# A hybrid attention and convolution layer: k turned once and copied over, two weight pieces paired, three folding products

## The chip, the cores and the metric
One Trainium2 chip, 8 cores, one launch. Every core computes 256 of the 2048 positions. The metric is the device time of the slowest core in microseconds, as the median of several executions.

## The reference, cut
```python
xn = rms_norm(x, norm_g)                       # x (1, 2048, 1024) float32
q, k, v, g_attn, b_gate, c_gate, h_in, g_conv = split(xn @ w_in)
                                               # 512, 128, 128, 512, 512, 512, 512, 512 columns
q, k = partial_rope(q), partial_rope(k)        # first 16 of each head's 64 dims
attn = sliding_window_sink_attention(q, k, v, sinks)   # 8 q heads, 2 kv heads, window 128
y_attn = attn * silu(g_attn)
y_conv = b_gate * conv3(c_gate * h_in) * silu(g_conv)  # causal, width 3
h = x + concat(y_attn, y_conv) @ w_out
out = rms_norm(h, final_g)
```

## The kernel before
A core works on its 256 own positions and a halo of 128 ahead of them: W = 384 columns, three tiles of 128. x comes in transposed, in KT = 8 pieces of 128 features ("k 0" to "k 7"). Every float32 product is made of three products of float32r halves: each operand is split into a high half (ScalarE copies it with rounding) and a low half (VectorE subtracts), and TensorE adds high by high, high by low and low by high.

The weights are 34 items of 128x1024 (512 KB): Q0 to Q3, K, V, then G, H, C, B, A (four each: the gate of the convolution, its two inputs h and c, its factor b, and the gate of attention), and O0 to O7. "B0" in the text is such an item, or its product.

**Feed.** For each k, `feed(k)` multiplies x by the K and V columns (256) and by the Q columns (512); `split_feed(k)` on ScalarE and VectorE makes the halves, in a ring of four. SyncE loads for each k: x (192 KB), the kv weights (128 KB), the q weights (256 KB), in runs of 512 bytes. The splitting of the kv weights of k waits for `kv_in[k]`, of q for `q_in[k]`.

**Norm.** ScalarE squares x two pieces at a time (`square_x`), VectorE adds the four results into `squares[0]` (128x768, `add_squares`), and `sums` folds it over partitions with six products by a column of ones, two for each tile (line 1154). VectorE adds EPS, GpSimd raises to -1/2 (line 383), `spread_r` turns r into rows (line 1162), `copy_r` takes them out of PSUM.

**Turns.** `copy_k`, `copy_q` bring k and q by tokens to SBUF, `rotate` (VectorE, four instructions) applies the rope with a table that `turn_rope` turns (line 1145: six transposes of 16 rows, cosines and sines apart). `turn_q`, `turn_k` (lines 1179, 1172) transpose them back. k is needed on partitions 0 to 63 and again on 64 to 127, since the high and the low half of q lie on the two halves of the partitions; before, `copy_k` writes each head's 64 dims twice side by side, so six transposes of 128 columns give both. `high_k`, `low_k` split the result into `k_st` for the scores (line 1191).

**The rest.** `product(j)` is 24 matmuls of 256 or 258 columns into one of three banks in turn; item j waits until the item three before it has been taken out of its bank (`released`): B0 waits for `scale_out(H[0])`. Four units of attention (scores, softmax, `turn_p`, `values`, with GpSimd's triangles) stand among the products; the output products (line 1221) need the halves of the gated results (`high_mix`, `low_mix`, line 828), and the norm of h ends the kernel.

Every engine runs a list written out in the order of its calls, with semaphores between them: an instruction whose wait isn't met holds everything behind it on its engine. `load_w` on SyncE goes through a ring of eight raw items.

## Time and profile before

| | |
|---|---|
| median of 3 runs | 129.14 us (128.9 to 129.37) |
| the profiled execution: time, span of its slowest core | 128.4 us, 126.9 us |
| spans of the cores | 125.2 to 126.9 us |
| granted TensorE clock of the slowest core | 0.993 |
| medians of the two dies | 126.2 and 126.0 us, clock 0.993 and 0.995 |
| PE, DVE, ACT, POOL busy | 93%, 75%, 63%, 15% |

PE is TensorE, DVE VectorE, ACT ScalarE, POOL GpSimd, SP SyncE; PEld is TensorE's weight load, which overlaps PE. Times of rows are microseconds from the span's start unless marked ns. `out<-in` names the tile written and those read; "<-" in brackets names what ended the idle time ahead of an instruction. A name may stand for several uses of one buffer: `probs` also holds the rope table and q by tokens, `attn` the squares and k by tokens, `w_split` the halves of the feed.

### The profile page before, as it was taken

The numbers are of one execution on the slowest core, as the hardware profiler recorded it, in microseconds if no ns is written. First come the engines' busy times: TensorE is split into PE (matmuls) and PEld (weight loads), VectorE is DVE, ScalarE is ACT, GpSimd is POOL, SyncE is SP. The second block draws the span as 40 slices with busy tenths as digits, with TensorE's granted clock in tenths as the row PEclk, the third lists the DMA queues.
The fourth block names the chain that finished last, engine by engine and source line by source line (L and its number), as shares of the span: only waits on it lengthen the run. The fifth ranks groups of instructions, "written<-read, shape, count | busy, mean of one in ns | idle before, by whom it ended". The sixth has DMA issues, their size and how long they took to land.

```text
span 126.9 us, 2760 instructions; the slowest of 8 cores (125.2 to 126.9 us)
## 1 busy us (share of the span) xinstructions
PE 117.7 (93%) x832; PEld 110.5 (87%) x832; DVE 94.9 (75%) x181; ACT 80.2 (63%) x172; POOL 19.6 (15%) x33
## 2 busy tenths in 40 slices
PE   4976999999999999999999999999999999999920
PEld 4955888899999999999999999999998988888910
DVE  1333799940799969998997989999879999950560
ACT  4145998734999259949778779998856536202440
POOL 3000000025000000240007028252610010000110
PEclk9999999999999999999999999999999999999997
DMA  2699989899999997945189281473800000000044
GB/s 69 142 189 303 250 231 303 268 260 316 323 311 337 333 222 262 363 187 168 36 218 325 92 285 50 141 231 124 305 31 3 3 0 0 0 5 0 0 165 168
DMA packets 13199, 22.27 MB, mean 176 GB/s; under 512 B 1520, under 2 KB 8816, under 8 KB 13184
## 3 DMA queue, kind: packets, MB, share of 16 engines
q1 hardware_dynamic: 12896, 21.89, 56.7%
q10 hardware_dynamic: 288, 0.20, 0.5%
q8 instruction: 7, 0.11, 0.4%
q14 instruction: 8, 0.07, 0.2%
HBM read 21.04 MB, written 1.05 MB: 174 GB/s over the span
## 4 chain that ended last, share of the span: by engine, by line
PE 86%; DMA 6%; SPq 2%; ACT 1%; issue 1%; POOLq 0%; DVE 0%; ACTq 0%; DVEq 0%
PE ps_proj L1132 45%; PE ps_s L1221 9%; PE ps_s L1097 8%; DMA w_raw<-in_w_items 6%; PE ps_t L1221 4%; PE ps_t L1090 4%; PE ps_s L1191 3%; PE ps_o L1214 3%; PE ps_r L1221 2%; PE ps_o L1221 2%; PE ps_o L1090 2%; PE ps_t L1202 1%; PE ps_r L1154 1%; SPq L341 1%; PE ps_s L1179 1%
## 5 line engine op out<-in xcount | busy, mean ns | idle before, releaser
L1132 PE MATMUL ps_proj<-x_hi,w_split 128*128 128x256 f32 (+1 forms) x320 | 59.8, 284 | 0.0
L1132 PEld LDWEIGHTS ps_proj<-x_hi,w_split 128*128 128x128 f32 x320 | 50.3, 190 | 0.2
L1132 PE MATMUL ps_proj<-x_lo,w_split 128*128 128x256 f32 (+1 forms) x160 | 45.2, 282 | 0.0
L697 DVE TENSOR_TENSOR w_split<-w_raw,w_split 128x1024 fp32r<-128x1024 f32 x28 | 33.6, 1222 | 3.4 <-ACT w_split L444 3.4
L444 ACT ACTIVATE w_split<-w_raw 128x1024 fp32r<-128x1024 f32 x28 | 29.1, 1066 | 4.0 <-PE ps_r L1221 2.0
L1132 PEld LDWEIGHTS ps_proj<-x_lo,w_split 128*128 128x128 f32 x160 | 30.4, 190 | 0.1
L1097 PE MATMUL ps_s<-w_split,x_hi 128*128 128x512 f32 x32 | 10.2, 400 | 1.5 <-ACT w_split L436 1.5
L390 POOL TENSOR_TENSOR x<-x,r_all 128x256 f32<-128x256 f32 x4 | 3.8, 950 | 37.3 <-DVE x L797 37.3
L1221 PE MATMUL ps_s<-w_split,mix_hi 128*128 128x512 f32 x32 | 9.2, 393 | 0.0
L692 DVE TENSOR_TENSOR w_split<-w_raw,w_split 128x512 fp32r<-128x512 f32 x8 | 5.5, 691 | 4.0 <-ACT w_split L436 3.9
L436 ACT ACTIVATE w_split<-w_raw 128x512 fp32r<-128x512 f32 x8 | 5.1, 632 | 4.9 <-DMA w_raw<-in_w_items 4.8
L1090 PEld LDWEIGHTS ps_t<-w_split,x_hi 128*128 128x128 f32 x32 | 5.6, 188 | 1.9 <-issue 1.1
L1097 PEld LDWEIGHTS ps_s<-w_split,x_hi 128*128 128x128 f32 x32 | 5.1, 188 | 2.1 <-issue 1.9
L1090 PE MATMUL ps_t<-w_split,x_hi 128*128 128x256 f32 x32 | 6.6, 289 | 0.3 <-ACT w_split L434 0.3
L514 ACT ACTIVATE probs<-probs,inv 128x128 f32<-128x128 f32 x16 | 5.1, 393 | 2.0 <-DVE inv L864 2.0
L1221 PEld LDWEIGHTS ps_s<-w_split,mix_hi 128*128 128x128 f32 x32 | 5.6, 188 | 0.9
L506 ACT ACTIVATE probs<-probs,neg_max 128x128 f32<-128x128 f32 x16 | 6.2, 389 | 0.2 <-DVE neg_max L851 0.2
L1082 PE MATMUL ps_proj<-k_st 128*128 128x384 f32 x13 | 4.3, 514 | 1.8 <-DVE k_st L895 1.8
L1221 PE MATMUL ps_t<-w_split,mix_hi 128*128 128x512 f32 x16 | 5.8, 392 | 0.0
L383 POOL TENSOR_TENSOR r<-mean_eps,minus_half 128x3 f32<-128x3 f32 x1 | 1.7, 1745 | 25.6 <-DVE mean_eps L708 25.6
L429 ACT ACTIVATE x_hi<-x,g_in 128x384 fp32r<-128x384 f32 x8 | 4.9, 608 | 1.3 <-DMA g_in<-in_g_in_t 1.3
L547 ACT ACTIVATE mix_hi<-x 128x256 fp32r<-128x256 f32 x8 | 3.2, 411 | 3.8 <-DVE x L814 3.6
(143 smaller groups left out, 212.1 us busy)
## 6 DMA issues: line engine op xcount, KB each, us to landing
w_raw<-in_w_items SPq DMA_DIRECT2D x28, 512.0 KB, 6.6
w_raw<-in_w_items SPq DMA_DIRECT2D x8, 256.0 KB, 6.7
x<-in_x_t SPq DMA_DIRECT2D x8, 192.0 KB, 6.1
w_raw<-in_w_items SPq DMA_DIRECT2D x8, 128.0 KB, 5.8
h<-in_x_own SPq DMA_DIRECT2D x1, 1024.0 KB, 8.6
x<-in_g_final SPq DMA_DIRECT2D x1, 512.0 KB, 6.3
out<-h SPq DMA_DIRECT2D x2, 256.0 KB, 2.1
out<-h SPq DMA_DIRECT2D x1, 320.0 KB, 2.5
```

What stands on the lines that cost most here:

```text
L429: act.activation(x_hi[:, k], x[:, k], ACT.Copy, scale=g_in[:, k:k + 1]).then_inc(x_hi_done, 1)
L436: act.activation(feed_split[:, k % RING, 0, 0:QC], feed_raw[:, k, 0:QC], ACT.Copy).then_inc(q_hi_done, 1)
L444: act.activation(w_split[:, split_slot(j), 0], w_raw[:, j % RAW], ACT.Copy).then_inc(w_hi, 1)
L506: act.activation(probs[:, un % 2, i], probs[:, un % 2, i], ACT.Exp, bias=neg_max[:, un, i:i + 1], scale=SCALE, accum_out=row_sum[:, un, i: ...
L514: ins = act.activation(probs[:, un % 2, i], probs[:, un % 2, i], ACT.Copy, scale=inv[:, un, i:i + 1])
L692: dve.tensor_tensor(feed_split[:, k % RING, 1, 0:QC], feed_raw[:, k, 0:QC], feed_split[:, k % RING, 0, 0:QC].bitcast(F32), ALU.subtract).t ...
L697: dve.tensor_tensor(w_split[:, split_slot(j), 1], w_raw[:, j % RAW], w_split[:, split_slot(j), 0].bitcast(F32), ALU.subtract).then_inc(w_l ...
L1082: pe.matmul(ps_proj[0][:, 0:W], k_st[:, 0, 0:P], k_st[:, 0], start=True, stop=True)
L1090: mm = pe.matmul(kv_bank[t], (x_hi, x_lo)[v][:, k, t * P:(t + 1) * P], hl[:, w, QC:], start=k == 0 and first and t != 1, stop=last and w == 1,
L1097: mm = pe.matmul(q_bank[b], (x_hi, x_lo)[v][:, k, (1 + b) * P:(2 + b) * P], hl[:, w, 0:QC], start=k == 0 and first, stop=last and w == 1)
L1132: mm = pe.matmul(bank(j), w_split[:, split_slot(j), w, k * P:(k + 1) * P], (x_hi, x_lo)[v][:, k, W - n:], start=k == 0 and i == 0, stop=k ...
L1221: return pe.matmul(ps_out[i], (mix_hi, mix_lo)[v][:, ITEMS[j][1], b * P:(b + 1) * P], w_split[:, split_slot(j), w, c0:c1], start=first, st ...
```

## The change
- The feed's weights come in seven pieces: k 5 and 6 share one kv and one q transfer, in runs of 1024 bytes; x of k 6 is issued behind them.
- VectorE folds the summed squares once more (`fold_squares`, 384 columns), and three products take the place of six; they stand behind k 7's feed instead of ahead of it, and r is spread behind G0's products.
- The rope table lies on 32 partitions, cosines above sines, loaded in two transfers; three transposes take the place of six, behind G1's products. `copy_q` waits for them.
- k by tokens is kept once (`copy_k` one instruction for a tile instead of two), rotated once, and turned with both heads in one transpose for a tile: head 0 comes out on partitions 0 to 63 and head 1 on 64 to 127. `high_k` and `low_k` split each head on its own 64 partitions. GpSimd then issues a transfer inside SBUF for each head that copies both halves to the other 64 partitions, and the first scores wait for both (`k_twice`).
- The turns of k and q stand ahead of H1's products; the first `values` stands behind the second `turn_p`. The lists of ScalarE and VectorE are written in another order throughout; the part up to the first scores is shown, the rest is the same calls moved by a few places.

```diff
+PIECES = [(0, 1), (1, 2), (2, 3), (3, 4), (4, 5), (5, 7), (7, 8)]
+PIECE_OF = [i for i, (k0, k1) in enumerate(PIECES) for k in range(k0, k1)]
...
-        feed_raw = flat(w_raw)[:, 0:KT * FC].rearrange("p (k c) -> p k c", k=KT)
+        def raw_piece(i, j0, j1):
+
+            k0, k1 = PIECES[i]
+            at = k0 * FC + j0 * (k1 - k0) * P
+            return flat(w_raw)[:, at:at + (j1 - j0) * (k1 - k0) * P].rearrange("p (j c) -> p j c", j=j1 - j0)
+
+        def raw_of(k, j0, j1):
+            i = PIECE_OF[k]
+            at = (k - PIECES[i][0]) * P
+            return raw_piece(i, j0, j1)[:, :, at:at + P]
+
+        def q_raw(k):
+            return raw_of(k, 0, 4)
+
+        def kv_raw(k):
+            return raw_of(k, 4, 6)
+
+        def by_item(columns):
+            return columns.rearrange("p (j c) -> p j c", c=P)
+
...
-        k_tok = flat(attn)[:, 0:TILES * KVC].rearrange("p (t g c) -> p t g c", t=TILES, g=N_KV_HEADS)
+        k_tok = flat(attn)[:, 0:TILES * P].rearrange("p (t g c) -> p t g c", t=TILES, g=N_KV_HEADS)
 
 
         squares = [flat(buf)[:, 0:2 * W] for buf in (attn, u, th, gate)]
-        rope_raw = probs[:, :, :, :].rearrange("p a i k -> p (a i k)")[0:ROT_DIM, 0:2 * W].rearrange(
-            "p (i t) -> p i t", i=2)
+        rope_raw = probs[:, :, :, :].rearrange("p a i k -> p (a i k)")[0:2 * ROT_DIM, 0:W]
...
-        turned_k = [ps_t, ps_o]
+        turned_k = ps_t[:, 0:W]
...
-            for k in range(KT):
-                rows = slice(k * P, (k + 1) * P)
-                sp.dma_start(x[:, k], x_t[:, k]).then_inc(x_in[k], 16)
-                sp.dma_start(feed_raw[:, k, QC:].rearrange("p (j c) -> p j c", c=P),
-                             w_items[4:6, :, rows].rearrange("j p c -> p j c")).then_inc(kv_in[k], 16)
-                sp.dma_start(feed_raw[:, k, 0:QC].rearrange("p (j c) -> p j c", c=P),
-                             w_items[0:4, :, rows].rearrange("j p c -> p j c")).then_inc(q_in[k], 16)
+            for i, (k0, k1) in enumerate(PIECES):
+                rows = slice(k0 * P, k1 * P)
+                sp.dma_start(x[:, k0], x_t[:, k0]).then_inc(x_in[k0], 16)
+                sp.dma_start(raw_piece(i, 4, 6), w_items[4:6, :, rows].rearrange("j p c -> p j c")).then_inc(kv_in[i], 16)
+                sp.dma_start(raw_piece(i, 0, 4), w_items[0:4, :, rows].rearrange("j p c -> p j c")).then_inc(q_in[i], 16)
+                for k in range(k0 + 1, k1):
+                    sp.dma_start(x[:, k], x_t[:, k]).then_inc(x_in[k], 16)
             for j in range(FEED, N):
                 load_w(j)
                 if j == ROPE_AFTER:
-                    sp.dma_start(rope_raw, rope[0:ROT_DIM]).then_inc(rope_in, 16)
+                    for i in range(2):
+                        sp.dma_start(rope_raw[i * ROT_DIM:(i + 1) * ROT_DIM], rope[0:ROT_DIM, i]).then_inc(rope_in, 16)
...
+            def copy_k_over():
+                for g in range(N_KV_HEADS):
+                    pool.wait_ge(k_lo, g + 1)
+                    pool.dma_start(k_st[k_rows(1 - g), 2 * g:2 * g + 2], k_st[k_rows(g), 2 * g:2 * g + 2])\
+                        .then_inc(k_twice, 16)
+
...
+            copy_k_over()
             scale_y(0)
...
                 k_sums = kv_bank[t][:, 0:P].rearrange("p (g c) -> p g c", g=N_KV_HEADS)
-                for half in range(2):
-                    ins = act.activation(k_tok[:, t, :, half * HEAD_DIM:(half + 1) * HEAD_DIM], k_sums, ACT.Copy,
-                                         scale=r[:, t:t + 1])
-                ins.then_inc(k_copied, 1)
+                act.activation(k_tok[:, t], k_sums, ACT.Copy, scale=r[:, t:t + 1]).then_inc(k_copied, 1)
 
...
             def copy_q(b):
                 act.wait_ge(fed, KT)
+
+                act.wait_ge(rope_turned, 1)
                 act.wait_ge(r_done, 1)
                 act.activation(q_tok[:, b], q_bank[b], ACT.Copy, scale=r[:, 1 + b:2 + b]).then_inc(q_copied, 1)
 
-            def high_k(n):
-                tiles = slice(0, 2) if n == 0 else slice(2, 3)
-                act.wait_ge(k_turned, n + 1)
-                for t in range(TILES)[tiles]:
-                    turned = turned_k[n][:, t % 2 * KVC:(t % 2 + 1) * KVC].rearrange("p (g c) -> p g c", g=N_KV_HEADS)
-                    ins = act.activation(k_st[:, 0::2, t * P:(t + 1) * P], turned, ACT.Copy)
-                ins.then_inc(k_hi, 1)
+            def high_k():
+                act.wait_ge(k_turned, 1)
+                for g in range(N_KV_HEADS):
+                    act.activation(k_st[k_rows(g), 2 * g], turned_k[k_rows(g)], ACT.Copy).then_inc(k_hi, 1)
 
...
+                if GATES.index(ITEMS[j]) >= TH:
+
+                    act.wait_ge(gated, GATES.index(ITEMS[j]) - TH + 1)
...
             split_feed(1)
             square_x(0)
             split_feed(2)
+            square_x(1)
             split_feed(3)
             split_feed(4)
-            square_x(1)
             square_x(2)
             split_feed(5)
             split_feed(6)
             square_x(3)
             split_feed(7)
             split_w(G[0])
+            split_w(G[1])
+            split_w(H[0])
+            copy_k(0)
+            split_w(C[0])
             copy_r()
-            split_w(G[1])
-            high_v(0)
-            split_w(H[0])
-            split_w(C[0])
-            copy_k(0)
             copy_k(1)
             copy_k(2)
+            copy_q(0)
+            copy_q(1)
+            high_v(0)
             split_w(H[1])
             high_v(1)
+            high_v(2)
             split_w(B[0])
-            tanh(G[0])
-            copy_q(0)
-            copy_q(1)
             split_w(C[1])
             split_w(G[2])
-            high_v(2)
-            first_tap(0)
+            tanh(G[0])
+            split_w(H[2])
+            high_k()
             high_q(0, 0)
             high_q(0, 1)
             high_q(1, 0)
+            first_tap(0)
             high_q(1, 1)
-            split_w(H[2])
-            high_k(0)
-            high_k(1)
+            tanh(G[1])
             split_w(B[1])
             split_w(C[2])
             split_w(G[3])
+            split_w(H[3])
             first_tap(1)
-            split_w(H[3])
+            high_mix(B[0])
             copy_before(0)
-            tanh(G[1])
-            tanh(G[2])
-            high_mix(B[0])
-            split_w(B[2])
-            split_w(C[3])
             copy_before(1)
             exps(0)
+            split_w(B[2])
             normalize(0)
-            split_w(A[0])
+            split_w(C[3])
...
+            def fold_squares():
+                dve.wait_ge(squares_added, KT // 2 - 1)
+                dve.tensor_tensor(squares[0][:, 0:W], squares[0][:, 0:W], squares[0][:, W:2 * W], ALU.add)\
+                    .then_inc(squares_folded, 1)
...
-            def low_k(n):
-                tiles = slice(0, 2) if n == 0 else slice(2, 3)
-                dve.wait_ge(k_hi, n + 1)
-                for t in range(TILES)[tiles]:
-                    turned = turned_k[n][:, t % 2 * KVC:(t % 2 + 1) * KVC].rearrange("p (g c) -> p g c", g=N_KV_HEADS)
-                    ins = dve.tensor_tensor(k_st[:, 1::2, t * P:(t + 1) * P], turned,
-                                            k_st[:, 0::2, t * P:(t + 1) * P].bitcast(F32), ALU.subtract)
-                ins.then_inc(k_lo, 1)
+            def low_k():
+                for g in range(N_KV_HEADS):
+                    dve.wait_ge(k_hi, g + 1)
+                    dve.tensor_tensor(k_st[k_rows(g), 2 * g + 1], turned_k[k_rows(g)],
+                                      k_st[k_rows(g), 2 * g].bitcast(F32), ALU.subtract).then_inc(k_lo, 1)
 
...
             split_feed(0)
             split_feed(1)
             split_feed(2)
+            add_squares(1)
             split_feed(3)
             split_feed(4)
-            add_squares(1)
             add_squares(2)
             split_feed(5)
             split_feed(6)
             add_squares(3)
+            fold_squares()
             split_feed(7)
+            split_w(G[0])
             mean_square()
-            split_w(G[0])
             split_w(G[1])
-            copy_rope()
             split_w(H[0])
             split_w(C[0])
-            negate_sinks()
             scale_out(G[0])
             scale_out(G[1])
+            copy_rope()
             rotate_k()
+            rotate_q()
+            low_v(0)
+            low_v(1)
+            low_v(2)
             split_w(H[1])
             split_w(B[0])
-            low_v(0)
+            split_w(C[1])
+            split_w(G[2])
             scale_out(H[0])
-            rotate_q()
-            silu(G[0])
+            low_k()
+            low_q(0, 0)
             conv_input(C[0])
-            low_v(1)
-            low_v(2)
-            add_tap(C[0], 1)
-            split_w(C[1])
-            low_q(0, 0)
             low_q(0, 1)
             low_q(1, 0)
-            split_w(G[2])
             split_w(H[2])
+            scale_out(H[1])
+            split_w(B[1])
+            silu(G[0])
+            add_tap(C[0], 1)
+            low_q(1, 1)
             add_tap(C[0], 2)
-            scale_out(H[1])
-            low_k(0)
+            conv_input(C[1])
             apply_gate(G[0])
-            conv_input(C[1])
-            low_k(1)
-            low_q(1, 1)
+            times_b(B[0])
             add_tap(C[1], 1)
-            times_b(B[0])
             add_tap(C[1], 2)
-            split_w(B[1])
-            scale_out(G[2])
+            split_w(C[2])
             copy_own(0)
...
             add_means(0, 1)
             finish(0)
             finish(1)
             weigh(0, 2)
+            add_means(1, 3)
             weigh(1, 3)
-            add_means(1, 3)
             add_last_mean(1, 4)
...
             def turn_rope():
-                pe.wait_ge(rope_in, 16)
+                pe.wait_ge(rope_in, 32)
                 pe.wait_ge(consts_made, 5)
                 pe.wait_ge(r_half_done, 1)
                 for t in range(TILES):
-                    for i in range(2):
-                        at = (t * 2 + i) * ROT_DIM
-                        mm = pe.transpose(rope_sums[:, at:at + ROT_DIM], rope_raw[:, i, t * P:(t + 1) * P],
-                                          ident[0:ROT_DIM, 0:ROT_DIM])
+                    at = t * 2 * ROT_DIM
+                    mm = pe.transpose(rope_sums[:, at:at + 2 * ROT_DIM], rope_raw[:, t * P:(t + 1) * P],
+                                      ident[0:2 * ROT_DIM, 0:2 * ROT_DIM])
                 mm.then_inc(rope_turned, 1)
 
             def sums():
-                pe.wait_ge(squares_added, KT // 2 - 1)
+                pe.wait_ge(squares_folded, 1)
                 for t in range(TILES):
-                    for k in range(2):
-                        at = k * W + t * P
-                        mm = pe.matmul(square_sums[:, t:t + 1], squares[0][:, at:at + P], ones[:, :],
-                                       start=k == 0, stop=k == 1)
+                    mm = pe.matmul(square_sums[:, t:t + 1], squares[0][:, t * P:(t + 1) * P], ones[:, :],
+                                   start=True, stop=True)
                 mm.then_inc(summed, 1)
 
             def spread_r():
...
                 pe.wait_ge(rotate_step, 4)
                 pe.wait_ge(v_lo, TILES)
                 for t in range(TILES):
-                    for g in range(N_KV_HEADS):
-                        at = t % 2 * KVC + g * P
-                        mm = pe.transpose(turned_k[t // 2][:, at:at + P], k_tok[:, t, g], ident[:, :])
-                    if t:
-                        mm.then_inc(k_turned, 1)
+                    mm = pe.transpose(turned_k[:, t * P:(t + 1) * P], k_tok[:, t].rearrange("p g c -> p (g c)"), ident[:, :])
+                mm.then_inc(k_turned, 1)
 
...
                     pe.wait_ge(k_lo, 2)
+                    pe.wait_ge(k_twice, 16 * N_KV_HEADS)
                     pe.wait_ge(q_lo, 2 * BLOCKS)
...
             feed(5)
             feed(6)
+            feed(7)
             sums()
-            feed(7)
+            product(G[0], 0, 8)
             spread_r()
-            product(G[0], 0, 8)
+            product(G[1], 0, 8)
             turn_rope()
-            product(G[1], 0, 8)
             product(H[0], 0, 8)
             product(C[0], 0, 8)
-            product(H[1], 0, 8)
+            turn_k()
             turn_q(0)
             turn_q(1)
-            turn_k()
+            product(H[1], 0, 8)
             product(B[0], 0, 8)
             product(C[1], 0, 8)
             product(G[2], 0, 8)
...
             turn_p(0)
             scores(2)
             product(G[3], 0, 8)
-            values(0)
             product(H[3], 0, 8)
             scores(3)
             turn_p(1)
+            values(0)
             product(B[2], 0, 8)
             product(C[3], 0, 8)
             values(1)
...
```

## Rows read from the trace of the kernel before

**Rows 1.** The page, busy time: us, share of the span, instructions, by engine.
```profile
PE 117.7 (93%) x832; PEld 110.5 (87%) x832; DVE 94.9 (75%) x181; ACT 80.2 (63%) x172; POOL 19.6 (15%) x33
```

**Rows 2.** Stretches: length; busy PE, PEld, DVE, ACT, POOL (instructions); clock; DMA share; GB/s.
```profile
13.50:121.40 107.90, 107.85 (x790) 102.01 (x789) 89.27 (x169) 73.11 (x159) 17.88 (x23) 1.00 0.57 176
26.15:27.38 1.23, 1.23 (x13) 1.23 (x13) 0.00 (x0) 1.06 (x1) 0.00 (x0) 1.00 1.24 323
46.80:55.40 8.60, 8.60 (x75) 8.60 (x74) 8.41 (x16) 7.71 (x12) 0.74 (x1) 1.00 0.98 305
121.40:126.90 5.50, 0.00 (x0) 0.00 (x0) 1.24 (x5) 1.09 (x3) 0.54 (x1) 0.84 0.38 142
```

**Rows 3.** The chain that ended last: start us, us, what.
```profile
26.15 1.23 PE ps_r L1154 x12
...
29.95 0.33 PE ps_r L1162 x3
...
33.15 0.47 PE ps_r L1145 x6
...
45.29 0.87 PE ps_s L1179 x8
46.16 0.43 PE ps_t L1172 x4
46.60 0.22 PE ps_o L1172 x2
...
55.42 0.96 PE ps_s L1191 x8
...
110.27 1.40 PE ps_s L1221 x6
```

**Rows 4.** Lines 1145 and 1172, weight loads: ns min/median/max, first and last start, forms.
```profile
L1145 PEld LDWEIGHTS ps_r<-ident,probs x6: 133/138/140, 33.1 to 33.4; 16*128 16x128 f32 x6
...
L1172 PEld LDWEIGHTS ps_t<-ident,attn x4: 141/143/144, 45.9 to 46.2; 128*128 128x128 f32 x4
```

**Rows 5.** Timeline of ACT in the feed: start us, us, instruction, [idle before].
```profile
11.71 0.83 ACT L449 ACTIVATE attn<-x 128x768 f32<-128x768 f32 x1
...
16.85 0.63 ACT L436 ACTIVATE w_split<-w_raw 128x512 fp32r<-128x512 f32 x1 [0.20 <-DMA w_raw<-in_w_items]
...
21.66 0.63 ACT L436 ACTIVATE w_split<-w_raw 128x512 fp32r<-128x512 f32 x1 [0.45 <-DMA w_raw<-in_w_items]
```

**Rows 6.** Timeline of PE where k 5's q weights are first used.
```profile
21.38 0.63 PE L1097 MATMUL ps_s<-w_split,x_hi 128*128 128x512 f32 x2
```

**Rows 7.** Timelines of DVE and POOL, from the feed to the turns.
```profile
18.32 0.96 DVE L704 TENSOR_TENSOR attn<-attn,u 128x768 f32<-128x768 f32 x1
...
24.94 0.68 DVE L692 TENSOR_TENSOR w_split<-w_raw,w_split 128x512 fp32r<-128x512 f32 x1
...
27.80 1.75 POOL L383 TENSOR_TENSOR r<-mean_eps,minus_half 128x3 f32<-128x3 f32 x1 [25.62 <-DVE mean_eps L708]
...
38.22 2.35 DVE L697 TENSOR_TENSOR w_split<-w_raw,w_split 128x1024 fp32r<-128x1024 f32 x2
```

**Rows 8.** Groups of instructions, shapes apart: busy us, mean ns, idle before.
```profile
L763 DVE TENSOR_TENSOR q_st<-ps_s,q_st 64x512 fp32r<-64x512 f32 x4 | 2.8, 689 | 1.2 <-ACT q_st L488 1.1
...
L488 ACT ACTIVATE q_st<-ps_s 64x512 fp32r<-64x512 f32 x4 | 2.4, 592 | 2.2 <-PE ps_s L1179 2.1
```

**Rows 9.** Issues to landing, us: of 45 to 60 us, of all w_raw, of the whole span.
```profile
w_raw<-in_w_items SPq DMA_DIRECT2D x4, 512.0 KB, 5.4
h<-in_x_own SPq DMA_DIRECT2D x1, 1024.0 KB, 8.6
...
DMA to landing us min/median/max: 2.9/6.2/12.8
...
out<-h SPq DMA_DIRECT2D x2, 256.0 KB, 2.1
```

**Rows 10.** Timeline of DVE where the low half of mix A1 is made.
```profile
108.21 0.42 DVE L828 TENSOR_TENSOR mix_lo<-x,mix_hi 128x256 fp32r<-128x256 f32 x1
```

More of the change, by code:

```diff
@@ L201, in hybrid_layer @@
         kv_bank = [ps_t[:, 0:KVC], ps_t[:, KVC:2 * KVC], ps_o[:, 0:KVC]]
-        turned_k = [ps_t, ps_o]
+        turned_k = ps_t[:, 0:W]
         turned_q = q_bank
         x_in = [sem(f"x_in{k}") for k in range(KT)]
-        kv_in = [sem(f"kv_in{k}") for k in range(KT)]
-        q_in = [sem(f"q_in{k}") for k in range(KT)]
+        kv_in = [sem(f"kv_in{i}") for i in range(len(PIECES))]
+        q_in = [sem(f"q_in{i}") for i in range(len(PIECES))]
         w_in_sbuf = [sem(f"w_in_sbuf{i}") for i in range(RAW)]
@@ L263, in hybrid_layer @@
         k_lo = sem("k_lo")
+        k_twice = sem("k_twice")
         v_lo = sem("v_lo")
@@ L627, in _ @@
             exps(2)
+            copy_before(3)
+            split_w(A[0])
+            split_w(A[1])
             copy_o(0)
             high_p(1)
-            copy_before(3)
-            split_w(A[1])
+            split_w(B[3])
+            split_w(A[2])
+            normalize(2)
             high_mix(B[1])
-            split_w(B[3])
-            normalize(2)
             exps(3)
-            split_w(A[2])
             high_p(2)
+            split_w(O[4])
             copy_o(1)
-            split_w(O[4])
             normalize(3)
             first_tap(3)
-            tanh(G[3])
-            tanh(A[0])
-            split_w(A[3])
             high_p(3)
             copy_o(2)
-            split_w(O[5])
+            tanh(G[3])
+            split_w(A[3])
+            tanh(A[0])
             tanh(A[1])
@@ L650, in _ @@
             copy_o(3)
+            split_w(O[5])
             split_w(O[6])
+            tanh(A[2])
             split_w(O[0])
@@ L977, in _ @@
             copy_own(0)
+            negate_sinks()
+            silu(G[1])
             maxima(0)
             with_sinks(0)
-            silu(G[1])
-            silu(G[2])
-            scale_out(H[2])
-            split_w(C[2])
+            scale_out(G[2])
             copy_own(1)
-            split_w(G[3])
+            apply_gate(G[1])
+            maxima(1)
+            low_mix(B[0])
             add_denominators(0)
             invert(0)
-            maxima(1)
+            scale_out(H[2])
@@ L1001, in _ @@
             split_w(B[2])
+            with_sinks(2)
+            add_tap(C[2], 1)
+            scale_out(G[3])
             split_w(C[3])
-            scale_out(G[3])
-            add_tap(C[2], 1)
-            scale_out(H[3])
+            add_denominators(2)
             add_tap(C[2], 2)
-            add_o(0)
-            add_denominators(2)
-            low_p(1)
             copy_own(3)
-            maxima(3)
             invert(2)
             split_w(A[0])
+            split_w(A[1])
+            low_p(1)
+            add_o(0)
+            maxima(3)
+            scale_out(H[3])
             with_sinks(3)
-            split_w(A[1])
-            low_mix(B[1])
+            apply_gate(G[2])
             split_w(B[3])
-            apply_gate(G[2])
             times_b(B[2])
+            split_w(A[2])
             low_p(2)
@@ L1040, in _ @@
             seed(0)
+            seed(1)
             scale_out(A[2])
-            seed(1)
+            low_mix(B[2])
             seed(2)
-            add_tap(C[3], 2)
             seed(3)
+            split_w(O[0])
             seed(4)
             apply_gate(G[3])
-            apply_gate(A[1])
             scale_out(A[3])
-            low_mix(B[2])
-            low_mix(A[0])
-            times_b(B[3])
-            split_w(O[0])
+            silu(A[0])
+            apply_gate(A[0])
+            silu(A[1])
             silu(A[2])
             silu(A[3])
+            low_mix(A[0])
+            apply_gate(A[1])
+            times_b(B[3])
+            apply_gate(A[2])
+            low_mix(A[1])
             split_w(O[1])
-            split_w(O[7])
-            low_mix(A[1])
-            split_w(O[2])
-            apply_gate(A[2])
             apply_gate(A[3])
@@ L1064, in _ @@
             low_mix(A[3])
+            split_w(O[7])
+            split_w(O[2])
             split_w(O[3])
```

56 lines of the change are left out of this document (28 added, 28 removed).

## Prediction

> **What bounds the kernel now.** I read the cores first, in the table above: all eight lie within 1.7 us and no die is held back, so one core can speak for all. The profiled execution took 128.4 us, of which the span is 126.9, so 1.5 us lie around it. Then the busy shares: TensorE (PE) 93%, VectorE (DVE) 75%, ScalarE (ACT) 63% [rows 1]. A share is an average, so the chain of waits and the stretches decide. By stretches, PE is busy from 13.5 to 121.4 us all the time but 0.05 us, at clock 1.00 [rows 2], and in the chain of waits every piece of that time is PE's; rows 3 are its pieces around the change. What is taken out of PE's queue there comes off the end, if nothing else becomes late; what other engines save is worth nothing by itself. Ahead of 13.5 us PE waits for the first loads, and behind 121.4 us stands a tail of 5.5 us [rows 2]; the change leaves both nearly alone (the swap of two small DVE instructions in the tail is not on its chain, which runs through ScalarE's last square).
>
> **PE work removed.** Three groups on the chain shrink [rows 3]. The folding products on the squares: 12 records in 1.23 us for 6 products become 6 for 3: 1.23/2 = 0.62 us. The rope turns: 6 in 0.47 us become 3: 0.24 us, if a turn of 32 rows costs what one of 16 costs. Its bound: three turns of 128 columns took 0.33 us [rows 3], so the three cost between 0.24 and 0.33 and save 0.14 to 0.24; 32 columns are nearer to 16, so I take 0.24. The turns of k: 0.43 + 0.22 = 0.65 us for 6 become 3: 0.33 us. Sum: 1.18 us, at the least 1.08.
>
> That the rope turn costs by its columns has a row beside it: loading 16 rows took 133 to 140 ns and loading 128 rows 141 to 144 [rows 4]. The Trainium skill, page "TensorE: Matmul & The Clock Gate", section "LDWEIGHTS (loading the stationary operand)", says the load goes by columns and not by rows. By that rule, the rows agree and the turn of 32 rows is no dearer.
>
> **The feed.** Weights of k 5 and 6 now come in two transfers instead of four, with x of k 6 behind them. The q weights of k 4 were there by 16.85 us and those of k 6 at 21.66 [rows 5], so two pieces of 576 KB took 4.8 us, about 245 GB/s, or 0.8 us for 192 KB. After, the pair's q weights wait for all that came before 21.66 but the 192 KB of x 6: about 20.9 us. ScalarE's copy of k 5 (0.63) ends near 21.5; PE wanted it at 21.38 [rows 6]. That is 0.1 us late. Were the pair as slow as the old k 6 (21.66), it would be 0.9 late; with its longer runs at the 323 GB/s of the big weights [rows 2], 786 KB would take 2.4 instead of 3.2 us and nothing is late. I take 0.1, range 0 to 0.9. The square moved ahead of k 3's copies delays them by 0.74 us (11.71 to 12.45 in its first use [rows 5]) less 0.2 of waiting for the load. k 3's q copy, done at 15.84, is then done near 16.4, and PE uses it at 16.44: nothing to spare, nothing lost; the sum moved on VectorE (0.96) has about 0.3.
>
> **The sums behind the feed.** They no longer stand ahead of k 7's products, so these start 1.23 us earlier, at 26.15. DVE's last result for k 7 was there at 25.6 (24.94 + 0.68 [rows 7]); the added folding (384 of the 768 columns that took 0.96 [rows 7]: about 0.6) makes it 26.2, and it is wanted near 28.1 (the feed's last products take 2.57 us, from 27.38 to 29.95 in the chain [rows 3], the last two of them 0.47). Then G0's products start at 26.15 + 2.48 + 0.62 = 29.25. Its weights land at 26.15, ScalarE ends at 27.3, DVE 1.2 later at 28.5: 0.75 us to spare, and it is ahead of the wait for the sums now. The mean goes DVE, then GpSimd 1.75 us [rows 7], to 31.3; the spreading of r on PE comes after G0's 2.87 us, at 32.1: hidden, with 0.8 to spare.
>
> **Turns of k and q, moved ahead of H1.** PE comes there at 29.25 + four products (11.6) + 0.6 = 41.4 us instead of 45.29. What must be done by then: ScalarE's two copies of q (1.3), which now wait for the rope's turn (35.6: 29.25 + 2.9 + 0.33 + 2.9 + 0.24), end at 36.9; ScalarE then does v 0, H1 (1.1) and v 1 and 2, to 38.9. DVE: rope copy to 36.1, rotating k (half the old columns, old instructions 0.25 to 0.36 us) to 37.1, rotating q (1.35, four instructions) to 38.4, the three low v (0.35 each, behind ScalarE's v 1 and 2) to 39.6. So 1.8 us to spare. Queued behind on DVE: H1, B0, C1, G2 at a pitch of 1.14 us (two in 2.35 [rows 7]) to 44.2, then H0 is taken out of its bank at 44.6, and B0's products want that bank at 41.4 + 0.33 + 0.87 + 2.9 = 45.5. That is 0.9 to spare; this is the narrowest place made by the new order. If low v came 1 us late, 0.1 us of PE would be lost.
>
> **The copies of k.** Now the new wait. The k turn's two high halves on ScalarE (four of 64x512 took 2.4 [rows 8], so 64x384 about 0.5 each, behind H2's copy, which ends at 43.6) end near 44.7; on DVE, behind H0's (64x512 took 0.69 [rows 8]), about 0.55 each, near 46.0. GpSimd then issues two transfers of 196 KB, and the first scores wait for both. PE reaches them at 45.5 + three products (8.6) = 54.2 us (55.42 before [rows 3]). So 8.2 us may pass from the last low half to landing. No transfer of this kind is in the trace. Nearest rows [rows 9]: a store of 256 KB from SBUF took 2.1 us with the engines idle; weights issued in 45 to 60 us took 5.4 (512 KB), the load of h 8.6 (1 MB, same stretch); the longest weight load 12.8. The copies are small and don't stand in SyncE's queue, but run where the transfer engines are 0.98 busy [rows 2]. I take 5.4 plus 0.4 of issue: landed at 51.8, hidden with 2.4 us to spare. At 8.6 it would be 0.8 late; at 12.8, 5.0. Their 0.39 MB at 305 GB/s cost the weights 1.3 us once, which PE's pace of 512 KB per 2.9 us hides. Behind the two waits in GpSimd's queue stands the scaling of y 0, wanted only after 52.8. The DVE's low halves of k, three instructions of 0.41 against two of 0.55, save nothing on the path.
>
> A rule that speaks against this edit: the Trainium skill, page "SBUF — State Buffer", section "SBUF: two separate sides", says that a transfer issued from GpSimd has its descriptors held up while VectorE runs a copy, cast or scalar instruction in its two-port form. The DVE's rows of 36 to 56 us hold tensor-tensor forms and a single 0.17 us one of another kind, so by that rule nothing is held up here. The page "DMA: Bandwidth & Descriptors", section "Anatomy of one DMA", gives 2.0 us plus bytes over 436 GB/s, an estimate of 2.5 us each; by it the copies land before 50 us and the sum stays the same.
>
> **Behind the first scores** PE's queue is the same but for the first value products, moved behind H3 and the turn of the second probabilities. With PE 1.1 us ahead, DVE and ACT must follow. The tightest old use I find: the low half of mix A1 was ready at 108.6, wanted at 110.27 [rows 10]; 1.7 us to spare become 0.5. I cost the new orders at 0, up to 1.
>
> **Sum:** -1.18 + 0.1 = -1.08 us. The profiled 128.4 becomes 127.3; against the median of 129.14, 0.74 above that execution, 128.0 us (a measurement tells about 0.3%, 0.4 us, from no change).
>
> **Rivals.** (a) *As above*, stalls of 0 to 0.4 us: 127.8 to 128.4, chance 0.66. (b) *The pair or the new orders eat it*: the pair's q weights land with the old k 6 (+0.9), or a DVE result falls behind a moved item in the last third (+0.5 to 1). For it: the margins of 0 to 0.5 us in the feed and at the mix halves. Against it: packets get longer, DVE has less to do. Time 128.5 to 129.4 (at the full 0.9 late: 129.14 - 1.18 + 0.9 = 128.9). Chance 0.2. (c) *The wait for the copies takes over*: landed after 54.2. It begins at a landing of 7.8 us (8.2 less the issue), and the kernel is slower by over 0.3% from 9.3 on (the 7.8, the 1.08 saved and 0.4). For it: the 8.6 and 12.8 rows and busy transfer engines. Against it: a fifth of h's bytes per copy, a queue of its own. At 12.8: 129.14 - 1.08 + 5.0 = 133.1; at 9.3, 129.5. Chance 0.11, mostly 0.08 of it slower. (d) *The edit does nothing*, because part of the PE records were not on the path: against it stands the unbroken PE chain. 129.1, chance 0.03.
>
> Faster by over 0.3%: (a) and half of (b), 0.76. Within: most of the rest of (b), (d) and a bit of (c), 0.14. Slower: 0.10. Range 127.4 to 129.3: below it lies only the removed 1.18 us with some scatter, and above it the late copies and the worst of (b), 2 in 10 together.
>
> **What would show it.** The page after: PE busy near 116.5 us; 6, 3 and 3 records at the folding, rope and k turns; no PE wait over 0.2 us in 16 to 26 us; the turns at 41.4; the first scores at 54.2 with no wait for GpSimd's queue; PE's end near 120.3. It is wrong if PE waits for a k_st transfer, for a bank at B0, or for mix halves behind 100 us.

## The result and the profile after

The changed kernel took 132.6 us, the median of four executions, and its ratio to the kernel before is 1.027 (95% interval 1.021 to 1.033). Forecast was 128.0. Executions in which one die ran at a lower clock are left out of every ratio here; where too few were left, no ratio is given.

The profiled execution took 131.91 us. Its page, busy time [rows 1 before]:

```profile
span 130.4 us, 2742 instructions; the slowest of 8 cores (126.5 to 130.4 us)
PE 118.9 (91%) x820; PEld 111.1 (85%) x820; DVE 95.5 (73%) x181; ACT 79.8 (61%) x168; POOL 21.7 (17%) x35
```

PE has 12 instructions fewer and is busy 1.2 us longer, with a lower share: it waits more, and part of its time it runs slower. The stretches of that core show where (columns as in [rows 2]):

```profile
13.50:30.10 16.60, 15.67 (x96) 13.65 (x95) 12.96 (x22) 11.67 (x20) 0.00 (x0) 1.00 0.92 264
...
55.00:57.10 2.10, 0.23 (x3) 0.05 (x2) 1.89 (x5) 0.42 (x1) 0.24 (x1) 1.00 1.02 326
57.10:59.20 2.10, 2.10 (x10) 2.10 (x11) 0.75 (x1) 0.00 (x0) 1.34 (x1) 0.50 0.71 283
59.20:62.70 3.50, 3.50 (x26) 3.50 (x26) 2.40 (x7) 0.69 (x1) 0.00 (x0) 0.81 0.51 156
62.70:124.90 62.20, 62.12 (x440) 58.08 (x438) 50.04 (x97) 40.24 (x101) 13.47 (x19) 1.00 0.26 88
```

Up to 30.1 us PE idles 0.9 us, in the feed. At 55 us it idles 1.9 us, and for the next 2.1 us its granted clock is 0.50, the lower of its two levels (1.2 of 2.4 GHz). Behind 62.7 us PE is busy without a break again. The chain names the cause (start us, us, what):

```profile
29.52 0.56 PE ps_r L1187 x6
...
36.33 0.30 PE ps_r L1180 x3
...
42.54 0.33 PE ps_t L1203 x3
...
47.20 9.64 DMA k_st<-k_st
...
57.09 2.04 PE ps_s L1222 x8
59.12 3.54 PE ps_proj L1168 x24
62.66 0.95 PE ps_s L1222 x8
```

The first three are the removed work, against [rows 3]: 1.23, 0.47 and 0.43 + 0.22 us became 0.56, 0.30 and 0.33, so 1.16 us saved. Then stands a link that the old chain hadn't: the second copy of k, 9.64 us from its issue. The eight matmuls behind it take 2.04 us instead of 0.96, H2's 24 take 3.54 instead of 2.87. The two transfers, by their tile (ns min/median/max, then landing):

```profile
L419 POOL DMA_DIRECT2D k_st<-k_st x2: 515/624/733, 46.5 to 47.2; - x2
...
DMA to landing us min/median/max: 8.3/9.0/9.6
```

All eight cores wait for them, 1.7 to 2.5 us. Three of the eight (0, 2 and 4) lose their clock after it, which costs core 2 1.75 us (2.04 + 3.54 less 0.96 and 2.87), core 0 1.5 and core 4 1.7. On the other five the first scores took 1.18 or 1.19 us, and H2's 24 matmuls 2.85 to 2.87. In the feed, ScalarE of core 2:

```profile
20.10 0.42 ACT L470 ACTIVATE w_split<-w_raw 128x256 fp32r<-128x256 f32 x1 [1.36 <-DMA w_raw<-in_w_items]
21.45 0.63 ACT L472 ACTIVATE w_split<-w_raw 128x512 fp32r<-128x512 f32 x1 [0.93 <-DMA w_raw<-in_w_items]
```

These are the pair's first pieces: the kv half landed at 20.1, the q half at 21.45, where [rows 5] has k 6's at 21.66. The other cores waited in the feed too, and the clock can fall there as well. Core 5 idled 1.64 us for the pair's q half, up to 21.49, and then ran slower (columns as above):

```profile
21.00:24.00 3.00, 2.51 (x11) 2.26 (x12) 2.55 (x5) 3.00 (x7) 0.00 (x0) 0.72 1.00 262
24.00:27.00 3.00, 3.00 (x15) 2.61 (x15) 2.57 (x5) 1.73 (x3) 0.00 (x0) 0.71 0.98 343
```

Core 5 waited 1.9 us for k_st later on and kept its clock.

### The profile page after: what moved, and what is told of

The parts are those of the page before. It is cut to its first block, busy times and chain, and to the rows that moved or that the text cites. A ratio compares the mean times of both kernels' runs of the same rounds, so it can differ in the third digit from the quotient of the medians.

```text
span 130.4 us, 2742 instructions; the slowest of 8 cores (126.5 to 130.4 us)
## 1 busy us (share of the span) xinstructions
PE 118.9 (91%) x820; PEld 111.1 (85%) x820; DVE 95.5 (73%) x181; ACT 79.8 (61%) x168; POOL 21.7 (17%) x35
## 4 chain that ended last, share of the span: by engine, by line
PE 68%; DMA 14%; SPq 8%; issue 3%; ACT 2%; DVE 1%; POOLq 0%; ACTq 0%; DVEq 0%; POOL 0%
PE ps_proj L1168 36%; PE ps_s L1252 8%; DMA k_st<-k_st 7%; DMA w_raw<-in_w_items 7%; PE ps_t L1252 4%; PE ps_s L1222 4%; SPq L369 4%; PE ps_s L1133 3%; SPq L370 3%; PE ps_o L1245 3%; PE ps_r L1252 2%; PE ps_o L1252 2%; SPq L371 2%; PE ps_t L1126 1%; PE ps_t L1233 1%
## 5 line engine op out<-in xcount | busy, mean ns | idle before, releaser
L1168 PE MATMUL ps_proj<-x_hi,w_split 128*128 128x256 f32 (+1 forms) x320 | 60.5, 286 | 0.0
L1168 PEld LDWEIGHTS ps_proj<-x_hi,w_split 128*128 128x128 f32 x320 | 51.0, 192 | 0.2
L480 ACT ACTIVATE w_split<-w_raw 128x1024 fp32r<-128x1024 f32 x28 | 28.5, 1055 | 2.8 <-DMA w_raw<-in_w_items 2.5
L1222 PE MATMUL ps_s<-k_st,q_st 128*128 128x256 f32 x32 | 5.5, 321 | 1.9 <-DMA k_st<-k_st 1.9
L425 POOL TENSOR_TENSOR x<-x,r_all 128x256 f32<-128x256 f32 x4 | 4.6, 1158 | 13.7 <-DVE x L833 13.7
L874 DVE COPY_PREDICATED probs<-own,ps_s 128x512 f32<-128x512 int32 x4 | 3.0, 752 | 4.9 <-ACT probs L531 2.7
L1222 PEld LDWEIGHTS ps_s<-k_st,q_st 128*128 128x128 f32 x32 | 4.8, 222 | 2.0 <-issue 2.0
L430 POOL TENSOR_SCALAR_AFFINE_SELECT pt_hi<-pt_hi 128x512 fp32r<-128x512 f32 x4 | 3.1, 774 | 19.7 <-ACT pt_hi L554 19.7
## 6 DMA issues: line engine op xcount, KB each, us to landing
h<-in_x_own SPq DMA_DIRECT2D x1, 1024.0 KB, 12.1
w_raw<-in_w_items SPq DMA_DIRECT2D x6, 128.0 KB, 6.6
```

The source lines that it names most:

```text
L480: act.activation(w_split[:, split_slot(j), 0], w_raw[:, j % RAW], ACT.Copy).then_inc(w_hi, 1)
L1168: mm = pe.matmul(bank(j), w_split[:, split_slot(j), w, k * P:(k + 1) * P], (x_hi, x_lo)[v][:, k, W - n:], start=k == 0 and i == 0, stop=k ...
L1222: mm = pe.matmul(ps_s[:, i // 2, (i % 2) * 2 * P:(i % 2 + 1) * 2 * P], q_st[:, g * GROUP + i, b * P:(b + 1) * P], k_st[:, 2 * g + part, b ...
```

## The experiments

Beside each ratio I give a second number, less exposed to single slow cores: the median span over all cores, of all executions of the kernel, whose granted clock was 0.965 or more. It is 129.4 us for the changed kernel; for the kernel before it was 126.3, 126.3, 126.35 and 126.5 in the four groups in which the experiments ran. The result's own group holds no such number for the kernel before.

**The first group: what the copies cost.** `e3_gpsimd_copy` makes the copies with instructions of GpSimd:

```diff
-                    pool.dma_start(k_st[k_rows(1 - g), 2 * g:2 * g + 2], k_st[k_rows(g), 2 * g:2 * g + 2])\
-                        .then_inc(k_twice, 16)
+                    pool.tensor_copy(k_st[k_rows(1 - g), 2 * g:2 * g + 2],
+                                     k_st[k_rows(g), 2 * g:2 * g + 2].bitcast(F32)).then_inc(k_twice, 16)
+                    pool.wait_ge(k_twice, 16 * (g + 1))
```

> The changed kernel with each transfer of k's halves replaced by one copy instruction on GpSimd itself (64x768, from one half of the partitions to the other), each completed before the next one. Theory (a transfer's way through the transfer engines is what is late, not the amount): each copy takes 1 to 2.5 us, both are done by 51 us, no wait at the first scores, no drop of the clock, ratio 1.000 to 1.004. Rival (GpSimd is slow at this size or is held up by VectorE's instructions): over 4 us a copy, the first scores still wait, ratio over 1.01.

Ratio 0.985 (0.975 to 0.995), core median 125.7. GpSimd's rows:

```profile
45.93 0.82 POOL L419 CAST k_st<-k_st 64x768 fp32r<-64x768 f32 x1 [8.84 <-DVE k_st L791]
46.94 0.82 POOL L419 CAST k_st<-k_st 64x768 fp32r<-64x768 f32 x1 [0.19 <-POOL k_st L419]
```

The same 192 KB are over in 0.82 us, both by 47.8, and no core waits for k_st. The kernel came out faster than its theory said, which had 1.000 to 1.004. `e4_quiet_loads` keeps the transfers and takes their company away:

```diff
             for j in range(FEED, N):
+                if j == 19:
+                    sp.wait_ge(k_twice, 16 * N_KV_HEADS)
                 load_w(j)
```

> The changed kernel with SyncE's loads from item 19 on (and h's behind item 20) held until the two copies have landed, so that the copies meet only what was already under way. Theory (the copies' 8.3 to 9.6 us from issue to landing are time spent among the loads): they land within 5 us, PE doesn't wait for them, ratio 1.000 to 1.006. Rival (a transfer issued from GpSimd is slow by itself): 8 to 9 us again, the wait stays, ratio 1.027 or above.

Ratio 1.000 (0.992 to 1.007), core median 125.85. The landings of its k_st transfers on the slowest core (2.7 to 4.8 us on the others), then the stretch in which they run, where the transfer engines are 0.49 busy:

```profile
DMA to landing us min/median/max: 2.8/3.3/3.9
```

```profile
47.50:51.00 3.50, 3.50 (x31) 3.50 (x30) 3.34 (x6) 2.30 (x5) 1.25 (x2) 1.00 0.49 115
```

In the changed kernel the stretch of the copies, 46.5 to 57.0, has them 1.06 busy at 305 GB/s. The loads that this edit holds back were issued there from about 42.9 to 45.2, just ahead of the copies, with h at 44.40. So it is the loads already under way that make 3.3 us into 9.0, and no core waited for k_st here either. `e2_scores_later` was to give the copies more time:

```diff
+            product(H[2], 0, 8)
             scores(0)
-            product(H[2], 0, 8)
             scores(1)
```

> The changed kernel with the first scores moved behind H2's products, so the copies of k have 2.9 us more to land. Theory (the wait for the copies, 1.9 us, and the lower clock behind it, 1.7 us, are the loss): PE waits less than 0.2 us for k_st, the granted clock stays at its upper level from 50 to 70 us, and the ratio is 1.000 to 1.004, the pair's 0.9 us and the saved 1.2 us cancelling. Rival (the new orders of ScalarE's and VectorE's lists make PE wait later on in any case): PE is idle elsewhere behind 57 us, ratio over 1.015.

It missed its aim. Core median 129.6, no ratio. PE's waits on its slowest core:

```profile
PE ps_proj L1168 <- DVE w_split L731: 1.9, 1, 1.9
PE ps_s L1222 <- DVE probs L874: 1.8, 1, 1.8
```

No wait for k_st is left, but two units' scores now stand side by side, and the second waits 1.8 us, on every core, for VectorE to empty the bank of the first: the edit's own fault. It shows that 2.9 us more are enough for the copies, and nothing on what their wait costs. `e1_own_pieces` undoes the pair alone:

```diff
-PIECES = [(0, 1), (1, 2), (2, 3), (3, 4), (4, 5), (5, 7), (7, 8)]
+PIECES = [(k, k + 1) for k in range(KT)]
```

> The changed kernel with k 5 and k 6 loaded apart again, in eight pieces; nothing else. Theory (the pair costs what it showed, some 0.9 us of PE's idle time ahead of k 5's q products, and the copies' wait costs the rest): the idle time near 21 us goes, the first scores and the copies both come 0.9 us earlier, their wait stays about 1.9 us, and the ratio to the kernel before falls from 1.027 to about 1.020. Rival (the lateness in the feed is swallowed by the later wait for the copies): the wait grows by what the feed gives, ratio still 1.027.

Ratio 1.011 (1.000 to 1.021), core median 128.8, 0.6 us below the changed kernel. In its profile the four cores that had waited at most 0.5 us in the feed (2, 3, 4 and 5) waited 2.0 to 2.9 us for k_st, and the four that had waited 1.3 to 2.5 us (0, 1, 6 and 7) waited 1.1 to 2.2. This points to the rival, that the copies take part of what the feed gives; it is one execution, and three of its cores (2, 6 and 7) lost their clock behind the wait.

**The second group: why they are late, and what the clock takes.** `e5_act_issue` issues them from ScalarE, behind its third high half of q, as plain float32:

```diff
...
+                    act.wait_ge(k_lo, g + 1)
+                    act.dma_start(k_st[k_rows(1 - g), 2 * g:2 * g + 2].bitcast(F32),
+                                  k_st[k_rows(g), 2 * g:2 * g + 2].bitcast(F32)).then_inc(k_twice, 16)
```

> The changed kernel with the two transfers of k's halves issued from ScalarE's queue instead of GpSimd's (behind the third high half of q), as plain float32 bytes. Theory (they are slow because they run among the loads, whoever issues them): 7 to 10 us from issue to landing, the first scores wait for k_st, the clock drops, ratio 1.02 or above. Rival (GpSimd's way of issuing, or the float32r type, is what is slow): they land within 5 us, no wait, ratio 1.000 or below.

```profile
L513 ACTq DMA_DIRECT2D k_st<-k_st x2: 518/588/657, 46.9 to 47.5; - x2
...
DMA to landing us min/median/max: 8.6/9.4/10.2
```

As slow as from GpSimd: neither the issuing engine nor the type is the cause. PE waited 0.7 to 1.9 us on every core. The ratio, 1.012 (1.009 to 1.015), is lower than forecast, as is the core median, 128.0. Part of it shows in the profile: the waits are shorter than the changed kernel's 1.7 to 2.5, and core 3 alone lost its clock (H2's 24 matmuls took 4.39 us there and about 2.87 on the others). Why, I did not find. `e6_filled_wait` gives PE work while it waits:

```diff
                 if un == 0:
+                    pe.wait_ge(*released(H[2]))
+                    for _ in range(18):
+                        pe.matmul(bank(H[2])[:, 0:T], x_hi[:, 0, 0:P], x_hi[:, 0, HALO:], start=True, stop=True)
                     pe.wait_ge(k_lo, 2)
```

> The changed kernel with 18 extra matmuls of 256 columns (2.1 us of PE's time, their results overwritten by H2's products) ahead of the wait of the first scores, so that PE isn't idle while the copies are under way. Theory (1.9 us of the loss is the wait, 1.7 us is what PE runs slower after it): the scores start when they did, near 57 us, but take 0.96 us instead of 2.04, and H2's products 2.9 instead of 3.5; the granted clock stays up, ratio lower than the changed kernel's by 0.010 to 0.013. Rival (the slower matmuls come from something else at that time, the transfers or GpSimd): scores and H2 take as long as before, ratio 1.027 or more.

The chain of its core 1 (the slowest core of that execution had been late at the rope's turn already):

```profile
55.19 2.39 PE ps_proj L1217 x18
57.58 0.96 PE ps_s L1225 x8
58.54 2.87 PE ps_proj L1168 x24
61.41 0.95 PE ps_s L1225 x8
```

The scores start 0.5 us later than on core 2 of the changed kernel, with the transfers landing after 8.1 to 9.3 us as before. They and H2's products take 0.96 and 2.87 instead of 2.04 and 3.54. On all eight cores H2's 24 matmuls took 2.86 or 2.87, though seven of them had idled 0.7 or 0.8 us ahead of the extra matmuls, for H2's bank. The ratio is 1.016 (1.013 to 1.018), 0.011 under the changed kernel, and the core median 129.0. So the slower matmuls go with the idle time ahead of them. How much of the 0.011 is the clock stays open, since `e5_act_issue`, with the idle time left in, came out lower still.

`e7_own_gpsimd` and `e8_gpsimd_again` are the kernel of `e3_gpsimd_copy` with k 5 and 6 apart ("own pieces") and as a pair.

> The kernel with GpSimd's copy instructions, and k 5 and k 6 loaded apart again. Theory (the pair costs some 0.9 us in the feed and nothing swallows it now): ratio lower by about 0.007 than with the pair in the same call. Rival (the pair is free or a gain, what came late was the transfer engines' pace on the slowest cores): the same or higher.

> The kernel with GpSimd's copy instructions once more, on the same chip as the one with k 5 and k 6 apart. Both theories: a ratio of 0.985 to 0.993 (1.2 us removed, up to 0.9 us given back in the feed); the difference between the two kernels of this call is what the pair costs.

Ratios 0.990 (0.985 to 0.995) and 0.996 (0.992 to 1.000), core medians 125.45 and 125.85. The difference of the ratios is the forecast one, but their intervals overlap; the pair's ratio itself lies above its forecast of 0.985 to 0.993.

**The third group: single parts on the kernel before.** `e9_folds_only` has `fold_squares`, three products and `sums()` behind `feed(7)`, but leaves `spread_r()` right behind it:

```diff
             feed(6)
+            feed(7)
             sums()
-            feed(7)
             spread_r()
```

> The kernel before with one part of the change alone: the added folding on VectorE, three folding products instead of six, behind k 7's feed. Theory (what leaves PE's unbroken chain comes off the end, by its size): 0.62 us less, ratio 0.994 to 0.996, the r chain still hidden or costing up to 0.3. Rival (the spreading of r now follows directly on a sum that ends later, GpSimd's 1.75 us lie bare): the spreading on PE stands ahead of G0's products as before, so PE waits about 2 us there, ratio 1.01.

The rival came: PE waited 2.3 us for r on all eight cores. Two cores of it, core 1 and core 2, from 28 to 60 us (columns as above):

```profile
28.00:34.00 6.00, 4.31 (x37) 4.18 (x38) 2.40 (x4) 3.70 (x6) 2.16 (x2) 1.00 0.96 276
34.00:60.00 26.00, 26.00 (x221) 26.00 (x221) 23.63 (x48) 19.96 (x36) 2.33 (x2) 1.00 0.81 273
```

```profile
28.00:34.00 6.00, 3.69 (x23) 3.64 (x23) 2.46 (x3) 2.94 (x6) 2.36 (x2) 0.79 0.99 309
34.00:60.00 26.00, 26.00 (x203) 25.84 (x203) 21.12 (x42) 17.52 (x30) 1.44 (x2) 0.86 0.78 244
```

Core 1 ends at 127.0 us, core 2 at 139.4. In all five executions some cores had a mean clock of 0.87 or less, and the kernel took 140.5 to 144.8 us; no ratio is given.

`e10_pair_only` puts the pair into the kernel before.

> The kernel before with k 5 and k 6 loaded in pairs, nothing else. Theory (the pair's q weights land 1 to 2 us later than k 5's did, and PE waits for them): 0.6 to 1.2 us more, an idle of PE ahead of k 5's q products on most cores, ratio 1.005 to 1.009. Rival (only with the squares moved and the sums behind does the lateness show): ratio 0.998 to 1.002.

Ratio 1.003 (0.999 to 1.008), core median 127.05 against 126.35: 0.7 us dearer by the medians, while the ratio doesn't tell it from nothing. `e11_r_first` moves `copy_r()` ahead of `split_w(C[0])` on ScalarE.

> The kernel with GpSimd's copy instructions and eight pieces, with r taken out of PSUM ahead of C0's split on ScalarE. Theory: the rope's turn on PE waits for r on single cores only (0.2 to 1.2 us in earlier profiles); with it gone the ratio is that of the same kernel without it, 0.989, or 0.002 less. Rival: C0's low half comes too late, ratio over 0.993.

Core median 126.7, no ratio. PE waited for a low half of weights on seven cores, 0.2 to 2.9 us, but not for C0's, as the rival says. The longest, on core 3:

```profile
32.26 0.36 PE L1169 MATMUL ps_proj<-x_hi,w_split 128*128 128x256 f32 x1 [2.90 <-DVE w_split L732]
```

This is the first matmul of G0, and the waits of the other six cores stand there too, between 28 and 32 us: G0's weights landed late, ahead of anything that the edit moves. No core waited for C0's low half or at the rope's turn. So the theory's mechanism came, and its worth in time stays open. `e12_small` is the kernel before in its old order, with k turned once (GpSimd's copy instructions) and the three products.

> The kernel before, its lists of instructions in their old order, with k turned once and copied by GpSimd's instructions, and three folding products. Theory: PE has 0.62 + 0.33 us less and no wait at the first scores (low halves of k end at 53, two copies of 0.8 us, scores at 54.5 or later); ratio 0.992 to 0.994, if the r chain is hidden; about 2 us more if it lies bare as in the kernel with the three products alone. Rival (the gain of 1 to 1.5% of the GpSimd copy kernels comes from the new orders): ratio 0.998 or above even with no new wait.

The r chain lay bare as in `e9_folds_only`, 2.3 us on seven cores, and the first scores waited 0.7 to 1.9 us for the low halves of q. It took 141.3 to 144.9 us. Like `e9_folds_only` it says nothing on the gain.

**The fourth group.** Open then were the worth of the removed work and the pair. `e13_folds_behind` has `spread_r()` behind G0 and `turn_rope()` behind G1, the rest as before; the other two repeat the pair's comparison.

> The kernel before with the added folding and three folding products behind k 7's feed, r spread behind G0's products and the rope turned behind G1's, as the change has them; k, its turns and the loads as before. Theory (PE's removed work counts by its size when the r chain is hidden): no wait of PE at the spreading, 0.62 us less, ratio 0.994 to 0.997. Rival (the feed gives it back, as ScalarE's and VectorE's results for k 7 are now wanted 1.2 us earlier): PE waits in the feed or at G0, ratio 0.999 or above.

> The kernel with GpSimd's copy instructions and k 5 and k 6 apart, again. Theory (the pair costs 0.4 to 0.9 us): ratio 0.987 to 0.992, below the same kernel with the pair by 0.003 to 0.007. Rival (the pair costs nothing): the two are equal within 0.002.

> The same kernel with the pair, in the same call. Theory: ratio 0.992 to 0.997. Rival: equal to the kernel with the two apart within 0.002.

`e13_folds_behind`: 0.997 (0.985 to 1.009), core median 126.05 against 126.5. `e15_gpsimd_pair`: 1.002 (0.996 to 1.008), core median 126.1. `e14_own_gpsimd`: no ratio, core median 125.7. The ratios decide nothing here, and the pair's misses its forecast of 0.992 to 0.997. The core medians all go one way: 0.45 us less for the folding alone, of 0.62 taken from PE; 0.8 and 0.85 less for the two kernels with own pieces, of 1.16; 0.4 more for the pair than for own pieces, both times. They are hints: the kernel before itself moved by 0.2 us between the groups. Part of what is missing shows on the slowest core of `e14_own_gpsimd`, ScalarE, then PE's wait:

```profile
27.05 1.06 ACT L481 ACTIVATE w_split<-w_raw 128x1024 fp32r<-128x1024 f32 x1 [2.81 <-DMA w_raw<-in_w_items]
```

```profile
PE ps_proj L1169 <- DVE w_split L732: 0.8, 1, 0.8
```

G0's weights land at 27.05, their halves are ready at 29.4, and PE, done with the feed 1.2 us sooner than before, waits for them. Two cores of eight with the pair, and four with own pieces, waited so in these two profiles, 0.2 to 1.6 us, and six in that of `e13_folds_behind`, 0.3 to 1.7.

## Why the prediction was wrong

- **What bounds the kernel:** right. PE's chain was unbroken, and the work removed from it measured 1.16 us against 1.18: folding 0.67 (0.62), rope 0.17 (0.24, inside its bounds), k 0.32 (0.33). A turn of 32 rows cost 0.10 us and one of 16 had cost 0.08, so it costs little more.
- **The copies of k: here it failed.** I took 5.4 us to landing, from the weights' row of 45 to 60 us [rows 9], and measured were 8.3 and 9.6 on the slowest core, with 0.52 and 0.73 of issue. The limit from which PE waits, 7.8 us, was right to a few tenths (9.6 less the wait of 1.9). The row that bore on it was the other one of the same stretch: h, issued at 45.9, 8.6 us. Among busy engines the landing tells how much is under way, not the transfer's own size; I read 5.4 as the price of something small. A queue of its own didn't help either. And the very change had moved VectorE's splits of C1 and G2 ahead, to which SyncE's loads are tied: the load behind h was issued at 45.16 instead of 49.97. In 45 to 60 us w_raw landed after 8.5 instead of 5.4 us, and h, issued at 44.40, after 12.1 instead of 8.6. I had costed what the copies do to the loads (1.3 us) and not what the loads do to the copies.
- **The price of that wait was a second miss.** Rival (c) gave 129.14 - 1.08 + (9.6 - 7.8) = 129.9 us. Missing was the clock: 1.5 to 1.75 us on the cores that lose it. No row of before shows PE idle between 13.5 and 121.4 us, so no row could price it; but neither did I name it as unknown.
- **The feed:** the place was right, the size not: 0.1 taken, 0.9 idle on the slowest core (my own upper bound), 0.7 us by the pair alone on the kernel before, 0.4 beside the new orders (core medians). Here too the clock was left out: core 5 ran at 0.72 and 0.71 from 21 to 27 us. The q half landed at 21.45, near the old k 6 (21.66), the case that I had bounded and not taken.
- **The rule on GpSimd's descriptors** (the Trainium skill, page "SBUF — State Buffer", section "SBUF: two separate sides") was the other suspect for a late transfer from GpSimd. The prediction was right to set it aside: ScalarE's issue landed as late, 8.6 to 10.2 us, in quiet GpSimd's landed in 2.8 to 3.9, and VectorE's rows of 46 to 57 us hold TENSOR_TENSOR and SCALAR_TENSOR_TENSOR alone. By the Trainium skill, page "DMA: Bandwidth & Descriptors", section "Issuing engines are not separate DMA queues", transfers of all issuers run on the same engines and interleave; with that rule the traces agree. The 2.5 us each that the prediction estimated from the same page are near the quiet landings and far from the 8.3 and 9.6 among the loads.
- **The turns and B0's bank** came where they were put (42.5 with the feed's 0.9 us, forecast 41.4), with no wait on the slowest core. Behind the first scores and H2 nothing was lost.
- **The sum:** 128.0 + 1.9 (wait) + 1.75 (clock) + 0.8 (feed) = 132.5, measured 132.6. This holds for a slow core that loses its clock; the median core paid 3.0 us (129.4 less 126.4), of which 1.9 and 0.9 less the saved 1.2 make 1.6. The other 1.4 are in part the clock on some cores, and in part unexplained.

Faster than the kernel before, by about 1%, was what kept the change and made the copies on GpSimd, in own pieces: 0.990 (0.985 to 0.995) in one group; a repeat gave no ratio. By core medians it gains 0.8 us of 126.4. The same kernel with the pair gave 0.985, 0.996 and 1.002 in three groups, so its gain is not settled.

## What to carry to other kernels

A small transfer that something waits for, put among a stream of prefetched loads, takes the stream's time and not its own: price it by the longest landing in that stretch, ask whether the same change makes the stream deeper, and where a compute engine that idles can copy the bytes, let it (0.82 us here against 9). On a PE that never idles, price the first wait that you add at the wait and, on some cores, a stretch at the lower clock; the slowest core sets the time. And work taken off the bound engine is worth its size only up to the next transfer: behind the feed it was G0's weights.

## What the runs showed of the hardware

- 192 KB within SBUF: 0.82 us as one GpSimd instruction (64x768, to the other half of the partitions); 2.8 to 3.9 us as a transfer with the engines 0.49 busy (2.7 to 4.8 on the other cores); 7.6 to 10.3 us in the changed kernel and in `e5_act_issue`, with them about full, whoever issued it.
- After about 2 us of idle at 55 us, three of eight cores were granted 0.50 of the clock for some 2 us or more; five were not. Two of the five (5 and 7) had lost it for a while in the feed, behind idles of 1.6 and 1.8 us. When all eight idled 2.3 us at about 29 us, in `e9_folds_only`, cores 2, 3, 6 and 7 had mean clocks of 0.85 to 0.86 over the whole span and ended at 138 to 139 us, the others at 127.0 to 130.4. On cores 6 and 7 the clock was still 1.00 from 28 to 34 us and 0.87 from 34 to 60, so a link to the idle time is not shown. What picks the cores was not tried.
- Runs of 1024 bytes instead of 512 did not make the pair land sooner than its bytes would have: its q half was there at 21.45 us on core 2, and the old rate of 245 GB/s gives 20.9.
